# Masking the diagonal key tiles of a chunk-causal attention: a bias of the exponential in place of a one-row matmul

**Trace summary.** How to read it: one execution, slowest core, us unless ns; L and a number is a source line. 1 busy time by engine, 2 the same in 40 slices (tenths; PEclk the granted TensorE clock), 3 DMA queues, 4 the chain that set the end, 5 groups by cost and what they waited for, 6 DMA issues and landing times.

```text
span 1688.0 us, 27635 instructions; the slowest of 8 cores (1680.0 to 1688.0 us)
## 1 busy us (share of the span) xinstructions
PE 1480.2 (88%) x8976; PEld 773.3 (46%) x9120; DVE 743.5 (44%) x1490; ACT 762.9 (45%) x1350; POOL 340.5 (20%) x297
## 2 busy tenths in 40 slices
PE   2898898879987999999828998988799989999997
PEld 1445566644433444444314465666444434444443
DVE  4424545457365223422444145554663652243224
ACT  5326676755453223322362266768454432233223
POOL 0000000004123333333300000000140333333343
PEclk9899999989998999999958999999899989999999
DMA  8311110100511434543230111101014114446442
GB/s 242 57 25 14 27 26 2 26 1 1 97 29 29 85 65 70 85 85 62 42 59 14 25 14 26 27 2 26 1 14 84 29 33 80 82 103 137 83 79 100
DMA packets 43355, 88.12 MB, mean 52 GB/s; under 512 B 2256, under 2 KB 33744, under 8 KB 39120
## 3 DMA queue, kind: packets, MB, share of 16 engines
q0 software_dynamic: 36592, 65.57, 23.7%
q1 hardware_dynamic: 6336, 20.12, 3.4%
q10 hardware_dynamic: 288, 0.66, 0.2%
HBM read 143.53 MB, written 8.39 MB: 90 GB/s over the span
## 4 chain that ended last, share of the span: by engine, by line
PE 76%; DVE 9%; issue 6%; ACT 3%; DMA 3%; POOL 2%; SPq 1%; DVEq 0%; ACTq 0%; POOLq 0%
PE PS L292 20%; PE PS L801 20%; PE PS L818 9%; PE PS L504 9%; PE PS L304 7%; PE PS L467 6%; PE PS L855 3%; POOL X L880 1%; DMA X<-x 1%; ACT JA L340 1%; PE PS L472 1%; PE PS L361 1%; DVE OT L874 1%; DVE VN L747 1%; DVE OUN L518 1%
## 5 line engine op out<-in xcount | busy, mean ns | idle before, releaser
L292 PE MATMUL PS<-HT,RING 128*128 128x512 bf16 x1718 | 396.1, 383 | 26.6 <-DVE QK L434 10.4
L491 ACT ACTIVATE PTB<-PS 128x512 bf16<-128x512 f32 x576 | 297.7, 573 | 127.5 <-PE PS L467 105.5
L801 PE MATMUL PS<-HT,RING 128*128 128x512 bf16 x1508 | 344.6, 383 | 6.6 <-DMA RING<-w_c 2.8
L805 ACT ACTIVATE GT<-PS,VPP 128x512 bf16<-128x512 f32 x192 | 131.5, 687 | 347.8 <-PE PS L801 347.7
L292 PEld LDWEIGHTS PS<-HT,RING 128*128 128x128 bf16 x1792 | 173.7, 99 | 224.1 <-issue 34.0
L504 PE MATMUL PS<-VA,PTB 128*128 128x130 bf16 x2176 | 220.9, 222 | 27.4 <-ACT PTB L491 10.4
L801 PEld LDWEIGHTS PS<-HT,RING 128*128 128x128 bf16 x1536 | 151.3, 99 | 189.6 <-issue 11.9
L467 PE MATMUL PS<-QK 128*128 128x256 bf16 (+1 forms) x1152 | 211.4, 270 | 0.0
L504 PEld LDWEIGHTS PS<-VA,PTB 128*128 128x128 bf16 x2176 | 146.1, 98 | 86.8 <-issue 56.7
L824 DVE TENSOR_TENSOR M<-PS,GT 128x512 f32<-128x512 f32 x64 | 44.3, 691 | 257.2 <-ACT GT L805 227.5
L830 POOL TENSOR_TENSOR M<-M 128x512 f32<-128x512 f32 x64 | 80.6, 1259 | 280.0 <-DVE M L827 262.9
(11 more groups left out here) (109 smaller groups left out, 1515.5 us busy)
## 6 DMA issues: line engine op xcount, KB each, us to landing
RING<-w_c POOLq DMA_DIRECT2D x32, 1152.0 KB, 9.4
RING<-w_in_p POOLq DMA_DIRECT2D x14, 1024.0 KB, 10.2
X<-x SPq DMA_DIRECT2D x16, 512.0 KB, 14.1
RING<-w_out_p POOLq DMA_DIRECT2D x8, 1024.0 KB, 8.7
y<-X SPq DMA_DIRECT2D x16, 512.0 KB, 2.7
RING<-w_in_p POOLq DMA_DIRECT2D x8, 512.0 KB, 5.4
GREP<-post_g_rep SPq DMA_DIRECT2D x2, 512.0 KB, 4.5
GREP<-pre_g_rep ACTq DMA_DIRECT2D x1, 512.0 KB, 7.0
```

The costliest lines, as they stand in the source:

```text
L292: ins = pe.matmul(out=bank(b), lhsT=W[:, k, col0:col0 + 128], rhs=HTb(k, tb), start=(k == 0), stop=(k == 7))
L491: S.op("act", lambda: act.activation(out=PTB[:, pb_, :, c0:256], in_=Sb[:, :, c0:256], func=AF.Exp, scale=0.125), reads=[bankreg(sb)], wri ...
L801: ins = pe.matmul(out=bank(b), lhsT=W[:, (n * 8 + k) * 128:(n * 8 + k + 1) * 128], rhs=HTb(k, tb), start=(k == 0), stop=(k == 7))
L805: S.op("act", lambda n=n, b=b, gi=gi: act.activation(out=GT[:, gi, n, :], in_=bank(b), func=AF.Sigmoid, bias=pp(l, n * 8 + c)), reads=[ban ...
```

**Timings so far.**

| | before |
|---|---|
| time, median of 3 executions (lowest to highest) | 1691.96 us (1691.64 to 1754.77) |
| span of the profiled execution, slowest core | 1688.0 us; its own device time is not listed apart from the three above |
| spans of the 8 cores | 1680.0 to 1688.0 us |
| busy: TensorE / VectorE / ScalarE / GpSimd | 88% / 44% / 45% / 20% of the span |
| granted TensorE clock, mean of core 0 | 0.958 |
| exponentials (line 491) | 576, 297.7 us busy; before them 127.5 us idle, most of it (105.5) until the scores of line 467 |
| values (line 504) | 2176 matmuls, 220.9 us busy |
| scores (line 467) | 1152 matmuls, 211.4 us busy |
| chain that ended last, by engine | TensorE 76%, VectorE 9%, issue 6%, ScalarE 3% |
| the same, by line | 292: 20%, 801: 20%, 818: 9%, 504: 9%, 304: 7%, 467: 6%, 472: 1% |

**Computes.**

```python
def diff_attention(q, k, v, lam):      # q, k: (B, H=4, 2, S=2048, 64); v: (B, H, S, 128)
    key_chunk = jnp.arange(S) // CHUNK                      # CHUNK = 64
    def attend_block(start):                                # blocks of 128 queries
        q_chunk = (start + jnp.arange(Q_BLOCK)) // CHUNK
        mask = key_chunk[None, :] <= q_chunk[:, None]
        s = jnp.einsum('bhmqd,bhmkd->bhmqk', qb, k).astype(jnp.float32) * scale   # 64 ** -0.5
        s = jnp.where(mask, s, -jnp.inf)
        p = jax.nn.softmax(s, axis=-1)
        a = p[:, :, 0] - lam * p[:, :, 1]
        return jnp.einsum('bhqk,bhkd->bhqd', a.astype(v.dtype), v)
```

**Modification.** The mask matmul and its two one-row operands are gone. In a diagonal item the exponential is done in two instructions: the 64 masked queries of both maps with a bias per partition (0 for keys 0 to 63, -30000 for keys 64 to 127), then the other queries as before. The bias column is loaded once, by a DMA on ScalarE's queue in place of two on GpSimd's. Both exponentials name the same probability buffer as written.

```diff
-    S.dma("pool", "mska", MA[:], mask_a_d, writes=["mska"])
-    S.dma("pool", "mskb", MB[:], mask_b_d, writes=["mskb"])
+    S.dma("act", "msk", MSK[:], mask_d, writes=["msk"])
...
-                                              start=(m == 0), stop=(r < 0 and m == 1), skip_group_check=True)
-                          if r >= 0:
-                              ins = pe.matmul(out=Sb[:, :, r * 128:r * 128 + 64], lhsT=MA[0:1, :],
-                                              rhs=MB[0:1, :].rearrange("p (m n) -> p m n", m=2),
-                                              start=False, stop=True, skip_group_check=True)
+                                              start=(m == 0), stop=(m == 1), skip_group_check=True)
...
+                      lo = c0
+                      if r >= 0:
+                          S.op("act", lambda: act.activation(out=PTB[:, pb_, :, c0:c0 + 64], in_=Sb[:, :, c0:c0 + 64],
+                                                             func=AF.Exp, scale=0.125, bias=MSK[:]),
+                               reads=[bankreg(sb), "msk"], writes=[f"pt{pb_}"])
+                          lo = c0 + 64
-                      S.op("act", lambda: act.activation(out=PTB[:, pb_, :, c0:256], in_=Sb[:, :, c0:256], func=AF.Exp,
+                      S.op("act", lambda: act.activation(out=PTB[:, pb_, :, lo:256], in_=Sb[:, :, lo:256], func=AF.Exp,
                                                          scale=0.125),
                            reads=[bankreg(sb)], writes=[f"pt{pb_}"])
...
-        "mask_a": (np.arange(128) >= 64).astype(f)[None, :], "mask_b": np.full((1, 128), -30000.0, f),
+        "mask_b": np.where(np.arange(128) >= 64, -30000.0, 0.0).astype(f)[:, None],
```

More of the change, by code:

```diff
@@ L159, in build @@
     rcnt_d = din("rcnt", [128, 4, 16])
-    mask_a_d = din("mask_a", [1, 128])
-    mask_b_d = din("mask_b", [1, 128])
+    mask_d = din("mask_b", [128, 1])
     y_d = nc.dram_tensor("y", [T, D], F32, kind="ExternalOutput").ap()
@@ L176, in build @@
     JL = nc.alloc_sbuf_tensor("JL", [128, 64], F32)
-    MA = nc.alloc_sbuf_tensor("MA", [1, 128], BF16)
-    MB = nc.alloc_sbuf_tensor("MB", [1, 128], BF16)
+    MSK = nc.alloc_sbuf_tensor("MSK", [128, 1], F32)
     PS = nc.alloc_psum_tensor("PS", [128, 8, 512], F32)
@@ L469, in fn @@
                                               rhs=QK[:, hb, m, qb * 256 + c0:(qb + 1) * 256],
-                                              start=(m == 0), stop=(r < 0 and m == 1), skip_group_check=True)
-                          if r >= 0:
-                              ins = pe.matmul(out=Sb[:, :, r * 128:r * 128 + 64], lhsT=MA[0:1, :],
-                                              rhs=MB[0:1, :].rearrange("p (m n) -> p m n", m=2),
-                                              start=False, stop=True, skip_group_check=True)
+                                              start=(m == 0), stop=(m == 1), skip_group_check=True)
                           return ins
-                      S.op("pe", fn, reads=[f"qk{hb}_1_{kt // 4}", f"qk{hb}_0_{qb // 2}", "mska", "mskb"],
+                      S.op("pe", fn, reads=[f"qk{hb}_1_{kt // 4}", f"qk{hb}_0_{qb // 2}"],
                            writes=[bankreg(sb)])
```

**Forecast.** The prediction took TensorE and ScalarE as nearly balanced in the attention, ScalarE slightly slower. The first three heads' gains and losses cancel and the last head costs 2 to 4 us a layer: +4 us, 1696 us, between 1682 and 1714.

**After the run.** The changed kernel takes 1699.33 us (median of 4, 1698.21 to 1700.77); the kernel before, run again beside it, 1691.8 us (median of 4, 1689.9 to 1754.77).

What follows compares the result with a forecast made beforehand.

Steps and rivals of the forecast that it cites:

- the picture of the attention: Attention: TensorE and ScalarE nearly balanced, 0.49 against 0.51 us a plain item; at the diagonal ScalarE idles 0.32 us for the mask.
- TensorE gains 0.16 us per diagonal item, 20 us over 128.: Diagonal items of the attention: the change removes about 0.16 us of TensorE work each, 20 us over 128.
- ScalarE gains 0.25 us per diagonal item, 32 us over 128.: Diagonal items: the second exponential adds about 0.25 us of ScalarE work each (0.17 fixed, 0.09 lost overlap), 32 us over 128.
- The fixed 0.17 us: Exponentials on ScalarE: about 0.17 us fixed per instruction plus 0.84 ns a column; a second instruction adds the 0.17 us.
- The other 0.09 us: Split exponentials sharing one buffer: the second waits for the first, losing the 0.09 us overlap (0.597 less 0.51).
- hidden and exposed items cancel: Heads 0 to 2: six of 16 diagonal items hidden beside projections, about -1 us a head; ten exposed, about +1 us.
- the last head pays 2 to 4 us a layer: Last head, no projections, ScalarE busy 18.67 of 20 us: 16 items at 0.1 to 0.25 us cost 2 to 4 us.
- Neither sum lands whole.: Attention: neither TensorE's 20 us gain nor ScalarE's 32 us cost shows fully, since waits and projections hide parts.
- The total is +4 us.: Whole kernel: the change costs 4 us, with a little more possible for the bias operand.
- The way to 1738 us: Attention: ScalarE binds every diagonal item, drain between halves nearer 0.2 us, +46 us; slower by over 2% given 0.05.

**Why the prediction was right in its direction, and what it left out.**

The prediction was 1696 us, between 1682 and 1714; the kernel took 1699.33. The direction and the range held, and so did the picture of the attention, in kind. That 1696 came so near is in part luck: the forecast gave the attention 4 us, where the mean core lost 2.1, and everything else nothing, where it lost 4.5. The main cause of the measured outcome: inside the attention the change is an almost even trade that loses 2.1 us on the mean core (220.5 to 221.5 and 220.4 to 221.5 us), and this small shift of where the attention ends costs more than twice as much again in stages that the change does not touch. The number that shows it: with masks and exponentials as they were and only a delay that made each attention 0.8 to 0.9 us longer, the kernel took 1700.69 us, 10.8 us more than without (1689.94); on the mean core the delay cost 6.4 us, of which the attention held 1.7, and the change 6.6.

- "TensorE gains 0.16 us per diagonal item, 20 us over 128." Nearly right: with the mask matmuls alone left out the two attention stages fell by 16.5 us. The time fell by only 10.3 us, since the other stages grew by 5.4 us.
- "ScalarE gains 0.25 us per diagonal item, 32 us over 128." Too small. The trace after shows 1.46 us for the two diagonal items of a query block in place of 0.80, 0.33 us each or 42 us. The missing term is the bias column, left unpriced in the prediction: 365 ns with it and 278 without, for the same 128 columns. The fixed 0.17 us is as told. The other 0.09 us came out by luck: the forecast took it for the overlap that is lost when one half waits for the other, but a second instruction that merely doesn't overlap costs its 0.17 us and no more. What the trace shows is an idle gap of the same size: the second half starts 0.45 us after a first half of 0.36.
- "In the first three heads hidden and exposed items cancel; the last head pays 2 to 4 us a layer." Right in kind. From the first value matmul of a head to that of the next, mean of the cores, the first three heads changed by -0.2 us in layer 1 and +0.3 in layer 2 in all, and the last head grew by 1.3 and 0.7 us. The last head was over-sized: twice 2 to 4 us is 4 to 8, of which the total took the lower end, and it measured 2.0.
- "Neither sum lands whole." Right, and now measured: with the split exponential added and the masks kept, the attention grew by 10.7 us; with the masks then out, by 2.1.
- "The total is +4 us." This step failed. It held a longer attention to cost just its own length. On the mean core the attention lost 2.1 us and the rest 4.5 us; on the slowest core, which is the time, the sum is 7.5 us. What the runs showed in its place: TensorE pauses for 7.56 us after each attention in either kernel, and the 64 matmuls behind the pause took 15.05 us before and 16.11 us after, the granted clock over the surrounding 70 us of the slowest core being 0.93 and 0.90. In the merge stage, where the waits for weights grew by 1.3 us, a wait of 2.78 us was followed by 24 matmuls in 5.34 us before, one of 2.75 us by 24 in 6.71 us after. The Trainium skill, page "TensorE: Matmul & The Clock Gate", section "What's actually happening", says that the gate's watch runs free of the program, so that the same kernel differs from run to run. The rows agree only in part: pauses of equal length do have unequal stretches behind them, but the kernel before had the short one on all eight cores in both layers (18.25 to 18.78 us from the end of the pause to the next stage), and the changed kernel the long one (19.40 to 19.68 us) in 13 of 16 cases.
- The part outside is tied to the attention's length: an unused load at the start, attention untouched, left the stages between and after the two attentions at 1114.0 us against 1113.7. It isn't a matter of later or earlier: without the mask matmuls, with an attention 8 us shorter, these stages lost 5.4 us as well. Of the attention lengths tried, that of the kernel before is the only one without the loss. With half of the merge weights loaded, so that none came late, the loss in these stages fell from 4.0 to 1.7 us: late weights and the lower clock behind them are a good half of it, and the longer low stretch behind the two pauses, 1.7 us, the rest.
- The way to 1738 us, ScalarE binding every item with nothing gained, didn't come: even with the masks kept, so that nothing was gained, the split cost 17 us.

Open: why the pause after the attention is followed by a longer low stretch when it comes about 1 us later. No run moved the pause in small steps; the delay shows only that moving it is enough. The clock also enters the attention stages themselves, which differ by 1 to 2 us between the cores of one kernel (219.6 to 220.9 us in layer 1 before), so how the 2.1 us divide between ScalarE's work and the clock is not shown.

**What to carry to other kernels.**

Where two engines pace a stage nearly equally, price each side of a trade alone and expect neither sum: the mask was worth 16.5 us of attention alone and 8.6 us beside the slower exponential. Splitting a ScalarE instruction costs its fixed time again, the bias operand, and a gap if the second half waits on the first through a shared buffer name; here 0.33 us a split, twice the matmul that it replaced. And read a change of half a per cent by stages, on the mean of the cores: time that appeared where the code is the same was here a matter of clock and arrival, and a bare delay of the same size tells whether the shift alone brings it.

**What the runs showed of the hardware that was not expected.**

A delay of 0.8 to 0.9 us in each of two stages made the slowest core 10.8 us slower. Pauses of TensorE of the same length (2.78 and 2.75 us, and 7.56 us in both kernels) were followed by different granted clocks: 24 matmuls in 5.34 or 6.71 us, 64 in 15.05 or 16.11 us. In the kernel before no wait for weights lowered the clock, the longest being 3.61 us; in the changed kernel one of 2.14 us was followed by 24 matmuls in 7.01 us. A ScalarE instruction that waits for the ScalarE instruction right before it started 0.09 us after that one's end, where exponentials into different buffers overlapped by 0.10 us. Kernels with an attention of 220.4 to 220.5 us a layer have mean clocks of 0.9591 to 0.9603, all others, longer or shorter, 0.9559 to 0.9571.
